# Retention heads: the scores directly behind the second stick-breaking head's value products

## The edit

On TensorE, the scores of the retention head move up, to stand directly behind the second stick-breaking head's value products; the transposes of the first value half follow the scores, and the panel product of the second value half follows these. The transposes of the second half, which stood behind the scores, then stand directly behind that panel product. On ScalarE, the high part of the first half is taken from the shared bank before the second half is copied out of its accumulator bank.

```diff
@@ -930,9 +930,9 @@
                     stick_sums(1)
                     h_gemm()
                     s_values(1)
-                    h_gemm()
+                    r_scores()
                     r_value_turns(0)
-                    r_scores()
+                    h_gemm()
                     r_value_turns(1)
                     h_gemm()
                     r_values()
@@ -1293,8 +1293,8 @@
                     stick_weights(1)
                     rotate_halves(m.rrk, m.rk, s["rotk2_in"], 64)
                     copy_out(m.rvT[0], s["rvT_ready"])
+                    r_values_out(0)
                     copy_out(m.rvT[1], s["rvT_ready"])
-                    r_values_out(0)
                     r_values_out(1)
                     sigmoid_out(m.rg[0], s["rsig_ready"], free=False)
                     log_exp_tables()
```

More of the change, by code:

```diff
@@ L932, in _ @@
                     s_values(1)
+                    r_scores()
+                    r_value_turns(0)
                     h_gemm()
-                    r_value_turns(0)
-                    r_scores()
                     r_value_turns(1)
```

## The program it belongs to

```python
def retention(q, k, v, log_gamma):          # chunks of 128 tokens
    ...
    def step(state, qkv):
        qc, kc, vc = qkv
        scores = jnp.einsum('bchd,bshd->bhcs', qc, kc) * decay[None]
        inner = jnp.einsum('bhcs,bshe->bche', scores, vc)
        cross = jnp.einsum('bchd,bhde->bche', qc, state) * q_decay[None, :, :, None]
        ...

def stick_breaking(q, k, v):                # blocks of 128 queries
    ...
        z = jnp.einsum('bthd,bshd->bhts', qb, kb) * scale
        log_beta = jax.nn.log_sigmoid(z)
        log_1m_beta = jnp.where(causal, log_beta - z, 0.0)
        after = lax.cumsum(log_1m_beta, axis=3, reverse=True) - log_1m_beta
        weights = jnp.where(causal, jnp.exp(log_beta + after), 0.0)
        outs.append(jnp.einsum('bhts,bshe->bthe', weights, vb))
    ...

def second_block(...):
    for l in range(DEPTH):                  # DEPTH = 2
        h = rmsnorm_2(x, g_mix[l])
        proj = jnp.matmul(h, w_in[l])
        q_r, k_r, v_r, g_r, q_s, k_s, v_s, gate_a, gate_b = jnp.split(proj, splits, axis=-1)
        q_r, k_r = rotary(q_r, pos), rotary(k_r, pos) * (RET_QK_DIM ** -0.5)
        ret = head_group_norm(retention(q_r, k_r, v_r, log_gamma)) * jax.nn.silu(g_r)
        sb = stick_breaking(q_s, k_s, v_s)
        merged = sigmoid(gate_a) * (ret @ p_ret[l]) + sigmoid(gate_b) * (sb @ p_sb[l])
        x = x + merged @ w_out[l]
        ...                                 # then an MLP of width 4096
```

## Where the time went without the edit

| | |
|---|---|
| time, median of 3 runs | 3440.01 us (3434.78 to 3441.78) |
| profiled execution: its own time, its span | 3437.03 us, 3435.2 us |
| TensorE busy (PE) | 3285.5 us, 96% of the span |
| VectorE busy (DVE) | 1425.4 us, 41% |
| ScalarE busy (ACT) | 875.1 us, 25% |
| GpSimd busy (POOL) | 1811.2 us, 53% |
| mean granted clock of TensorE | 0.986 of full speed |
| chain that ended last | PE 81%, DVE 10%, issue 4%, ACT 2% |

### One profiled run, no edit

The page is one execution under the profiler, slowest core; times in us unless marked ns, Lnnn a source line. Parts: engine busy times, 40 slices in busy tenths (PEclk is TensorE's granted clock), DMA queues, the critical chain, the costliest instruction groups (busy, mean ns, idle before and its releaser), DMA issues.

```text
span 3435.2 us, 47206 instructions
## 1 busy us (share of the span) xinstructions
PE 3285.5 (96%) x15600; PEld 2718.0 (79%) x15616; DVE 1425.4 (41%) x2199; ACT 875.1 (25%) x1813; POOL 1811.2 (53%) x1028
## 2 busy tenths in 40 slices
PE   6998999999998999999999999999899999999998
PEld 4777888877777888877787887888778787878887
DVE  7877552127876551125555112111155553121021
ACT  4554431014553330022222002101122220022020
POOL 3444455663443546654444665666544445656664
PEclk9999999999999999999999999999999999999999
DMA  3222222222221212222222222222222222222222
GB/s 106 75 88 65 72 74 86 93 94 74 81 84 56 79 67 94 95 95 77 76 76 68 97 97 84 95 98 98 81 74 73 82 76 86 98 85 93 97 98 98
DMA packets 87982, 290.68 MB, mean 85 GB/s; under 512 B 12832, under 2 KB 13536, under 8 KB 87920
## 3 DMA queue, kind: packets, MB, share of 16 engines
q1 hardware_dynamic: 75024, 273.25, 23.8%
q10 hardware_dynamic: 12896, 16.64, 1.8%
HBM read 275.13 MB, written 2.10 MB: 81 GB/s over the span
## 4 chain that ended last, share of the span: by engine, by line
PE 81%; DVE 10%; issue 4%; ACT 2%; DMA 1%; ACTq 1%; DVEq 0%
PE bank L557 26%; PE bank L559 25%; PE bank L558 25%; DVE sp_lo L1355 1%; PE bank L625 1%; DVE sw_hi L1354 1%; PE bank L743 1%; PE bank L606 1%; DVE xq L1423 1%; ACTq L1037 1%; PE bank L654 1%; DMA rrq<-rq 1%; DVE k_hi L1354 1%; DVE rrq L1418 1%; DVE xk L1423 1%
## 5 line engine op out<-in xcount | busy, mean ns | idle before, releaser
L538 POOL TENSOR_SCALAR w_hi<-raw 128x1024 fp32r<-128x1024 f32 x512 | 555.8, 1086 | 1557.6 <-DMA raw<-in_w_in 1083.6
L541 POOL TENSOR_TENSOR w_lo<-raw,w_hi 128x1024 fp32r<-128x1024 f32 x512 | 1255.3, 2452 | 42.7
L557 PE MATMUL bank<-h_lo,w_hi 128*128 128x512 f32 x2816 | 1121.2, 398 | 0.2
L559 PE MATMUL bank<-h_hi,w_hi 128*128 128x512 f32 x2816 | 1100.1, 391 | 0.0
L558 PE MATMUL bank<-h_hi,w_lo 128*128 128x512 f32 x2816 | 1100.0, 391 | 0.0
L559 PEld LDWEIGHTS bank<-h_hi,w_hi 128*128 128x128 f32 x2816 | 530.9, 189 | 113.7
L557 PEld LDWEIGHTS bank<-h_lo,w_hi 128*128 128x128 f32 x2816 | 532.2, 189 | 108.2 <-issue 1.7
L558 PEld LDWEIGHTS bank<-h_hi,w_lo 128*128 128x128 f32 x2816 | 532.5, 189 | 105.1
L1380 DVE TENSOR_TENSOR x<-x,bank 128x512 f32 x64 | 44.0, 688 | 458.1 <-PE bank L559 458.1
L557 PE MATMUL bank<-w_lo,up_hi 128*128 128x512 f32 x512 | 199.2, 389 | 0.0
L558 PE MATMUL bank<-w_hi,up_lo 128*128 128x512 f32 x512 | 199.2, 389 | 0.0
(11 more groups left out here) (308 smaller groups left out, 4670.3 us busy)
## 6 DMA issues: line engine op xcount, KB each, us to landing
raw<-in_w_in SPq DMA_DIRECT2D x288, 512.0 KB, 3.3
raw<-in_w_up SPq DMA_DIRECT2D x64, 512.0 KB, 3.3
raw<-in_w_down SPq DMA_DIRECT2D x64, 512.0 KB, 3.3
raw<-in_w_out_a SPq DMA_DIRECT2D x16, 512.0 KB, 3.2
raw<-in_w_out_b SPq DMA_DIRECT2D x16, 512.0 KB, 3.3
raw<-in_w_o SPq DMA_DIRECT2D x16, 512.0 KB, 3.3
raw<-in_p_ret SPq DMA_DIRECT2D x16, 512.0 KB, 3.3
raw<-in_p_sb SPq DMA_DIRECT2D x16, 512.0 KB, 3.3
```

What stands on the lines that cost most here:

```text
L538: nc.gpsimd.tensor_scalar(m.w_hi[:, slot], m.raw[:, slot], 1.0, 0.0, ALU.mult, ALU.add).then_inc(s["w_step"], 1)
L541: nc.gpsimd.tensor_tensor(m.w_lo[:, slot], m.raw[:, slot], m.w_hi[:, slot].bitcast(F32), ALU.subtract).then_inc(s["split"], 1)
L557: nc.tensor.matmul(dst, hi, rhs_lo, start=first, stop=False, **more)
L559: return nc.tensor.matmul(dst, hi, rhs_hi, start=False, stop=last, **more)
```

## Forecast, written ahead of the run

The prediction took TensorE, busy 96% of the span, to bound the kernel where the change acts. Its waits summed as 19 + 7.5 - 11.9 = about +14.5 us, giving 3454.5 us, with a range of 3446 to 3462.

## Measured

Change in run time: +0.65%.

The changed kernel takes 3460.18 us (median of 4 runs, 3458.26 to 3465.64) against 3439.27 us of the kernel before: 20.9 us more, a ratio of 1.0065 with a 95% interval of 1.0047 to 1.0082. The change makes the kernel slower by about 0.65%, clear of the spread between runs.

A forecast was written before the change was run, and what follows sets the result against it.

The forecast's parts named there:

- The scores will wait for k: Retention loop, eight turns: TensorE's moved scores wait for VectorE's low part of rotated k, 18.3 us, about 19 with signals.
- The transposes of the second value half will wait for ScalarE's copy of it: Retention loop: second value transposes, right behind their panel product, wait for ScalarE's copy, 0.9 us a turn, 7.5 us.
- The retention value products will stop waiting for their weights: Retention loop: the value products' wait for VectorE, 1.5 us a turn, vanishes, a gain of 11.9 us in all.
- ScalarE's order costs nothing: ScalarE in the retention loop: the later copy order keeps the transposed first half ahead of it and costs nothing.

## Looking back

### Why the prediction was right, and what it had missing

**The main cause.** The retention scores were moved directly behind the second stick-breaking head's value products, and there VectorE has not yet finished the low part of the rotated k. TensorE, which bounds the kernel, waits for it in each of the eight turns of the retention loop (four heads in each of two layers): 14.6 us in the profiled execution. With the scores reading q in place of k, and so without that wait alone, the changed kernel took 3431.6 us, against 3460.2 us with it and 3438.2 us for the kernel before, timed beside it. That one wait, with what follows from it, is worth more than the whole loss.

**The forecast was slower, by 14.5 us to 3454.5 us, with a range of 3446 to 3462 us; measured were 3460.2 us, 20.9 us slower than the 3439.3 us of the kernel before.** The direction and the mechanism held: three terms, all waits of TensorE, none from more work. One was sized too large, and a fourth term was missing.

- *The scores will wait for k, 18.3 us by the gaps in the old trace, 19 with signals.* The wait came, but with 14.6 us. It is set by VectorE's chain from the weights of the second stick-breaking head to the low part of k. That chain kept its place, so the old trace could be read for it; its length, though, is 3.1, 3.8 or some 6 us, by where GpSimd's split of a weight panel falls beside it, and this doesn't stay in the same turns. The seventh turn was forecast with 1.9 us and the eighth with 4.0 us; each came to 1.0 us. The fourth was forecast with 1.8 us and came to 2.8 us. In the kernel with only the transposes' wait taken away, the wait for k was 19.4 us.
- *The transposes of the second value half will wait for ScalarE's copy of it, 7.5 us.* That wait came with 7.3 us, 0.92 us a turn. With these transposes turning the first half, which is long ready, the kernel took 3451.0 us, 9.2 us less than the changed one.
- *The retention value products will stop waiting for their weights, a gain of 11.9 us.* That wait is gone from the trace, and with both new waits taken away the kernel took 3425.2 us, 13.0 us below the kernel before. So the gain was real; it was outweighed.
- *ScalarE's order costs nothing.* Alone in the old kernel it gave 3438.4 us against 3438.2 us. Under the new order of TensorE it was not tested apart.

**The term that was missing** is TensorE's own speed. The prediction counted idle time alone and took the matmuls as they were. In four of the eight turns after the change the granted clock fell, to 0.50 in the worst stretches (1.2 GHz in place of 2.4), and the same matmuls took 717.7 us in the eight turns where they took 709.3 us before: 8.4 us, nearly as much as the 9.2 us by which the waits grew. The two make up the 17.6 us by which the turns grew. Without the wait for k the busy time was 709.4 us again, with the wait for k but without that of the transposes 716.3 us. So this loss goes with the wait for k. The mean granted clock of all timed executions agrees: 0.982 to 0.985 in the changed kernel, 0.985 to 0.988 in the same kernel without the wait for k and in the kernel before.

Not all of it begins there. In turns 2, 5 and 6 the clock fell within the scores, right behind their wait for k, and each turn lost 1.6 us. In turn 4 it fell earlier, in the stick-breaking value products behind a wait of 1.88 us for their own weights, and stayed low through the wait for k and the scores; that turn lost 3.4 us, the largest single part. Falls at that earlier place were also seen in kernels without a wait for k, at about 1.6 us each: one with the scores reading q, two with both new waits gone, one with ScalarE's order alone.

**The nearness of the time is in part luck.** The waits grew by 9.2 us and not by 14.5 us. Without the lower clock (8.4 us) and the 3.6 us by which the profiled execution differs outside the turns, the loss would have been about 9 us, well below the forecast.

**What stays open.** Why the clock fell in turns 2, 4, 5 and 6 and not in the others, isn't shown, nor whether the fall in turn 4 would have come without the wait for k. By the medians the wait for k is worth 28.6 us, by the turns of the profiled executions 21.9 us; the profiled executions themselves differ by 25.8 us, and what makes the 3.9 us outside the turns isn't shown.

### What to carry to other kernels

Before a consumer is moved ahead of a block of independent work, look at when its latest operand is ready in the old trace, and not at whether it waits there today: by the old trace the panel product that stood in between hid 1.1 to 4.0 us a turn of VectorE's chain, and the scores in the same way hid some 0.9 us of ScalarE's copy. A wait that is removed and one that is added can be summed from the rows of the old profile, and here that sum had the right sign and the right parts; where an operand's time varies from turn to turn, as k's did, the sum needs a range, since the variation doesn't stay in its turns. When the engine that bounds the kernel is TensorE, allow for slower matmuls behind a new idle stretch: here they cost 8.4 us beside 14.6 us of waits for k, while the 7.3 us of waits for the copy brought no such loss.

### What the hardware showed that was not expected

**The clock fell after short waits, and not each time.** In turn 2 after the change TensorE waited 1.55 us for the weights of the stick-breaking value products, worked for some 2 us, and waited 1.71 us for the low part of k; the scores that followed began at the full clock and changed pace within a few matmuls (timeline of PE):

```profile
1674.34 0.50 PE L557 MATMUL bank<-sp_lo,sv_hi 128*128 128x512 f32 x1 [1.55 <-DVE sp_lo L1355]
...
1678.17 0.50 PE L557 MATMUL bank<-rq_lo,rk_hi 128*128 128x512 f32 x1 [1.71 <-DVE rk_lo L1355]
...
1678.98 0.33 PE L557 MATMUL bank<-rq_lo,rk_hi 128*128 128x384 f32 x1
1679.15 0.44 PE L558 MATMUL bank<-rq_hi,rk_lo 128*128 128x384 f32 x1
1679.38 0.53 PE L559 MATMUL bank<-rq_hi,rk_hi 128*128 128x384 f32 x1
```

A matmul of 384 columns goes from 0.33 to 0.53 us. Turn 1 had waits of 1.62 and 1.70 us at the same places and kept a clock of 1.00. In turn 4 the clock fell ahead of the wait for k, within the first value products behind the wait for their weights (sp_lo):

```profile
1862.90 0.50 PE L557 MATMUL bank<-sp_lo,sv_hi 128*128 128x512 f32 x1 [1.88 <-DVE sp_lo L1355]
1863.23 0.39 PE L558 MATMUL bank<-sw_hi,sv_lo 128*128 128x512 f32 x1
1863.46 0.53 PE L559 MATMUL bank<-sw_hi,sv_hi 128*128 128x512 f32 x1
...
1868.88 0.80 PE L557 MATMUL bank<-rq_lo,rk_hi 128*128 128x512 f32 x1 [2.76 <-DVE rk_lo L1355]
```

The kernel before had waits of up to 1.94 us for sp_lo in these turns, and its clock fell in none of them. Here are three stretches of the trace after, from the first score to the last in turn 1, turn 5 and turn 4 (columns as in the view by turns):

```profile
1584.34:1586.30 1.96, 1.96 (x12) 1.83 (x13) 1.24 (x2) 0.00 (x0) 1.96 (x1) 1.00 0.00 0
...
2563.02:2566.38 3.36, 3.36 (x12) 3.08 (x13) 1.23 (x2) 0.00 (x0) 0.00 (x0) 0.54 0.00 0
1868.88:1872.46 3.58, 3.58 (x12) 3.29 (x13) 1.24 (x2) 0.00 (x0) 0.00 (x0) 0.50 0.00 0
```

The same twelve matmuls took 1.96 us at full clock and 3.58 us at half.

**VectorE's split costs 0.69, 1.41 or 2.71 us, by what GpSimd does beside it.** The low part of k (rk_lo) in turns 2, 3 and 4 after the change, with GpSimd's split of a weight panel, which begins with w_hi as soon as the panel has been loaded and goes on with w_lo (timelines of DVE and POOL):

```profile
1676.41 1.17 POOL L538 TENSOR_SCALAR w_hi<-raw 128x1024 fp32r<-128x1024 f32 x1 [4.33 <-DMA raw<-in_w_in]
1676.71 1.41 DVE L1355 TENSOR_TENSOR rk_lo<-rk,rk_hi 128x512 fp32r<-128x512 f32 x1
...
1771.82 0.69 DVE L1355 TENSOR_TENSOR rk_lo<-rk,rk_hi 128x512 fp32r<-128x512 f32 x1
1772.03 1.39 POOL L538 TENSOR_SCALAR w_hi<-raw 128x1024 fp32r<-128x1024 f32 x1 [3.99 <-DMA raw<-in_w_in]
...
1865.89 2.39 POOL L541 TENSOR_TENSOR w_lo<-raw,w_hi 128x1024 fp32r<-128x1024 f32 x1
1866.12 2.71 DVE L1355 TENSOR_TENSOR rk_lo<-rk,rk_hi 128x512 fp32r<-128x512 f32 x1
```

In turn 3 the subtraction starts 0.21 us ahead of GpSimd's w_hi and takes 0.69 us, as in turns 7 and 8, where it is also the first to start. In turn 4 it starts 0.23 us behind GpSimd's w_lo and ends 0.55 us after it, at 1868.83 against 1868.28; in turn 2 it starts 0.30 us behind the shorter w_hi and ends 0.54 us after it. In all five turns in which GpSimd was first, it ends 0.54 to 0.56 us after GpSimd's instruction: it looks as if it had waited for GpSimd to end. The wait of the scores follows it: 1.0 us in turn 3, 1.7 us in turn 2, 2.8 us in turn 4, where the value products before it were slow, and 3.7 us in turn 5, where they weren't.

The Trainium skill, page "SBUF — State Buffer", section "Who interferes with whom", states that a VectorE instruction with two SBUF inputs contends with a GpSimd instruction that reads SBUF, and that whichever starts first blocks the other. This trace agrees, with 0.69 us where VectorE was first and 1.41 and 2.71 us where GpSimd was.
